# Split-weight matmuls of a decoder step: high part first, low part by VectorE alone

## The chip, the cores and the metric

The kernel runs as one program on the 8 cores of one Trainium2 chip. Cores 0 to 3 are one die, cores 4 to 7 the other. The metric is the device time of the slowest core in microseconds (us); lower is better. Each core works on its own 64 prompt tokens and one sample token, and reads all the weights itself. No core waits for another.

## The reference, cut to what matters

```python
def reference(...):                      # one layer, 2048 features, 512 prompt tokens, 8 sample tokens
    hn = rms_norm(hp, norm1_g)
    bg, cg, xc, q, k, v = split(hn @ w_in)               # 2048 x 4608
    cy = short_conv(pad(cg * xc), conv_w)                # 3 taps
    ao = attn_prompt(rope(q), rope(k), v, attn_sinks)    # window of 128, sinks
    hp = hp + concat(rms_norm(bg * cy), rms_norm(ao)) @ w_out     # 2048 x 2048
    hn = rms_norm(hp, norm2_g)
    hp = hp + (silu(hn @ w_gate) * (hn @ w_up)) @ w_down          # 2048 x 5632, 5632 x 2048
    return rms_norm(hp, final_norm_g), new caches ...
```

Everything is float32. The kernel multiplies in TensorE's reduced float32 type and keeps the accuracy by splitting: a number is a high part, rounded to that type, plus a low part, the remainder. A product x·w becomes x_hi·w_hi + x_lo·w_hi + x_hi·w_lo, three matmuls.

## The kernel before, in words

**Units.** All weights come as 184 units. A unit is four 128x512 tiles side by side (128x2048 numbers, 1 MB); the loops number them in the order of use: 36 of the input projection (units 0 to 3 for keys and values, which have two outputs, 4 to 11 queries, 12 to 35 the convolution's gates and value), 16 of the output projection (36 to 51), 88 of gate and up in 11 rounds of 8 (52 to 139), and 44 of the down projection (140 to 183). `LAST` is 183.

**The path of a unit.** SyncE issues its load into one of 10 `raw` buffers (L398 waits on `unit_done` until the unit ten before is finished). ScalarE rounds it to `w_hi`, one of 4 buffers (`hi`, L683, which waits for the unit four before). The remainder goes to `w_lo`: before the change, VectorE subtracts the first 1664 columns (`lo`, L974) and GpSimd the last 384 (`lo`, L1252). Then TensorE runs the unit (`unit`, L432 to L434): for each of the four tiles k the three matmuls hi·w_hi, hi·w_lo, lo·w_hi in a row. The last raises `unit_done`.

**Fineness.** `parts(n)` says in how many pieces ScalarE and VectorE make a unit's parts: 4 for unit 0 and for the last seven units (`QUARTERED`), 2 for the other units of the down projection but the last seven (`HALVED`), 1 elsewhere. `FINE` lists the units that are also loaded in four DMAs of 256 KB. `ALONE` lists the last eight, whose low part VectorE makes alone. In unit 0 GpSimd makes tile 1.

**The order of the other work** is written out by hand: each engine loops over the units n and does, after its part of unit n, what `if n == ...` names. On TensorE: transposes (L440, L450), the 16 one-column matmuls that sum the squares of the window's tokens (`sum_squares`, L470, after unit 4), scores and values, the sums over features (L539, after units 38 and 41). On VectorE: rotary embedding, maxima and sums of the softmax, the convolution's product `yc` (L1041, L1043), residuals. On GpSimd: the three taps of the convolution (`convolve`, L1266 to L1272) after its low part of units 27 and 37, and the DMAs of the new caches.

**The end.** After unit 183 the last 512 columns are squared on ScalarE, the root and its reciprocal are taken, VectorE and ScalarE scale the output and two DMAs store it.

## Time and profile before

| | |
|---|---|
| median of 3 runs | 605.48 us (605.31 to 605.97) |
| profiled execution | 613.77 us; span of its slowest core, core 3: 612.2 us; outside the span 1.6 us |
| spans of the cores in it | 605.8, 604.1, 611.9, 612.2 / 603.5, 602.8, 599.8, 601.9 us |
| mean granted TensorE clock | 0.975, 0.977, 0.944, 0.942 / 0.982, 0.989, 0.992, 0.987 |
| busy on core 3 | TensorE 578.0, VectorE 464.5, ScalarE 415.8, GpSimd 407.2 us |
| DMA on core 3 | 196.83 MB, mean 321 GB/s |

The span runs from a core's first to its last instruction. TensorE's busy time counts matmuls with modelled ends, which overlap: a busy share near 1 doesn't say that it runs at its peak, and the starts of successive matmuls are the better measure. The DMA share is that of the core's 16 DMA engines. The granted clock is a share of 2.4 GHz. "idle before <-releaser" is how long an engine sat still before an instruction, and which instruction or transfer ended it.

### The profile page before, as it was taken

To read this page: it belongs to the slowest core of one execution; us is meant where nothing else is said; L and a number is where in the kernel's file an instruction comes from. 1 tells how busy PE (TensorE), PEld (TensorE's weight loads), DVE (VectorE), ACT (ScalarE), POOL (GpSimd) and SP (SyncE) were. 2 spreads that over 40 slices of the span, in tenths; PEclk is the share of its full clock that TensorE was granted. 3 is DMA by queue.
4 is the path that set the end of the run, shared out by engine and by line. 5 is a ranking of instruction groups with operands and counts; after the bars stand their busy time and mean duration, and the time that the engine had idled before them with its cause. 6 is when DMAs were issued, how large, how long until landed. Compare 5 with 4: busy or idle time off the path is not lost.

```text
span 612.2 us, 8161 instructions; the slowest of 8 cores (599.8 to 612.2 us)
## 1 busy us (share of the span) xinstructions
PE 578.0 (94%) x2528; PEld 345.3 (56%) x2528; DVE 464.5 (76%) x396; ACT 415.8 (68%) x422; POOL 407.2 (67%) x204
## 2 busy tenths in 40 slices
PE   4999999999899999999999999998999899999995
PEld 3675666566565656556655555554555456555552
DVE  3749986976669989787666666666667998989894
ACT  4956666876758887777666666666666777666673
POOL 1564663694868699999898888888887534355200
PEclk9977888888879999999999999999999899999998
DMA  8999999997989999999999999999999999999991
GB/s 229 335 341 337 336 328 339 338 322 249 317 261 298 329 337 340 345 343 335 338 340 343 341 343 332 333 341 341 340 344 343 329 341 339 340 341 345 329 310 46
DMA packets 29861, 196.83 MB, mean 321 GB/s; under 512 B 3636, under 2 KB 4318, under 8 KB 6652
## 3 DMA queue, kind: packets, MB, share of 16 engines
q1 hardware_dynamic: 29150, 195.32, 95.0%
q0 software_dynamic: 304, 0.69, 0.3%
q8 instruction: 22, 0.36, 0.2%
q10 hardware_dynamic: 366, 0.31, 0.2%
q14 instruction: 19, 0.16, 0.1%
HBM read 195.08 MB, written 1.21 MB: 321 GB/s over the span
## 4 chain that ended last, share of the span: by engine, by line
PE 58%; DMA 28%; DVE 4%; ACT 3%; issue 3%; POOL 2%; SPq 0%; DVEq 0%; ACTq 0%; POOLq 0%
PE bank L432 18%; PE bank L434 18%; PE bank L433 18%; DMA raw<-w_ff_in 15%; DMA raw<-w_down_in 11%; ACT w_hi L683 3%; DVE w_lo L974 2%; DMA raw<-w_in_in 2%; POOL w_lo L1252 1%; POOL taps L1266 1%; PE bank L440 1%; PE bank L470 1%; DVE f_tok L1128 0%; PE bank L539 0%; DVE score L1080 0%
## 5 line engine op out<-in xcount | busy, mean ns | idle before, releaser
L1252 POOL TENSOR_TENSOR w_lo<-raw,w_hi 128x384 fp32r<-128x384 f32 (+1 forms) x176 | 388.5, 2216 | 170.6 <-ACT w_hi L683 169.4
L974 DVE TENSOR_TENSOR w_lo<-raw,w_hi 128x1664 fp32r<-128x1664 f32 (+2 forms) x244 | 405.7, 1692 | 115.8 <-ACT w_hi L683 113.6
L683 ACT ACTIVATE w_hi<-raw 128x2048 fp32r<-128x2048 f32 (+2 forms) x245 | 357.4, 1485 | 137.1 <-DMA raw<-w_ff_in 62.4
L432 PE MATMUL bank<-w_hi,hn_hi 128*67 128x512 f32 x352 | 139.4, 396 | 3.3 <-DVE w_lo L974 2.8
L434 PE MATMUL bank<-w_hi,hn_lo 128*67 128x512 f32 x352 | 138.5, 393 | 0.0
L433 PE MATMUL bank<-w_lo,hn_hi 128*67 128x512 f32 x352 | 138.1, 392 | 0.0
L432 PE MATMUL bank<-w_hi,f_hi 128*67 128x512 f32 x176 | 70.6, 401 | 3.2 <-DVE w_lo L974 2.0
L432 PE MATMUL bank<-w_hi,x_hi 128*67 128x512 f32 (+1 forms) x160 | 71.1, 444 | 1.9 <-DVE w_lo L974 1.8
L432 PEld LDWEIGHTS bank<-w_hi,hn_hi 128*67 128x67 f32 x352 | 48.2, 137 | 42.8 <-issue 13.0
L434 PE MATMUL bank<-w_hi,x_lo 128*67 128x512 f32 (+1 forms) x160 | 70.1, 438 | 0.0
L433 PE MATMUL bank<-w_lo,x_hi 128*67 128x512 f32 (+1 forms) x160 | 70.0, 438 | 0.0
L433 PE MATMUL bank<-w_lo,f_hi 128*67 128x512 f32 x176 | 69.8, 397 | 0.0
L434 PE MATMUL bank<-w_hi,f_lo 128*67 128x512 f32 x176 | 69.7, 396 | 0.0
L434 PEld LDWEIGHTS bank<-w_hi,hn_lo 128*67 128x67 f32 x352 | 48.2, 137 | 33.1
L433 PEld LDWEIGHTS bank<-w_lo,hn_hi 128*67 128x67 f32 x352 | 48.4, 137 | 29.7
L432 PEld LDWEIGHTS bank<-w_hi,f_hi 128*67 128x67 f32 x176 | 24.4, 138 | 22.0 <-issue 6.7
L432 PEld LDWEIGHTS bank<-w_hi,x_hi 128*67 128x67 f32 (+1 forms) x160 | 26.4, 165 | 18.1 <-issue 4.0
L434 PEld LDWEIGHTS bank<-w_hi,x_lo 128*67 128x67 f32 (+1 forms) x160 | 26.3, 164 | 16.5 <-issue 1.0
L433 PEld LDWEIGHTS bank<-w_lo,x_hi 128*67 128x67 f32 (+1 forms) x160 | 26.4, 165 | 15.0 <-issue 0.8
L434 PEld LDWEIGHTS bank<-w_hi,f_lo 128*67 128x67 f32 x176 | 24.4, 139 | 16.8 <-issue 0.6
L433 PEld LDWEIGHTS bank<-w_lo,f_hi 128*67 128x67 f32 x176 | 24.5, 139 | 15.8 <-issue 0.7
L432 PE MATMUL bank<-w_hi,mo_hi 128*67 128x512 f32 x64 | 27.1, 424 | 2.3 <-POOL w_lo L1252 1.7
(165 smaller groups left out, 305.8 us busy)
## 6 DMA issues: line engine op xcount, KB each, us to landing
raw<-w_ff_in SPq DMA_DIRECT2D x88, 1024.0 KB, 21.1
raw<-w_down_in SPq DMA_DIRECT2D x42, 1024.0 KB, 23.3
raw<-w_in_in SPq DMA_DIRECT2D x35, 1024.0 KB, 14.5
raw<-w_out_in SPq DMA_DIRECT2D x16, 1024.0 KB, 6.9
raw<-w_down_in SPq DMA_DIRECT2D x8, 256.0 KB, 21.7
x_t<-x_t_in SPq DMA_DIRECT2D x4, 390.0 KB, 10.2
raw<-w_in_in SPq DMA_DIRECT2D x4, 256.0 KB, 7.3
y_out<-x_blk SPq DMA_DIRECT2D x1, 325.0 KB
```

The lines of the kernel that those rows point to most:

```text
L432: mm(out, hi, w[0], start=first and k == 0, stop=False)
L433: mm(out, hi, w[1], start=False, stop=False)
L434: done = mm(out, lo, w[0], start=False, stop=last and k == UK - 1)
L440: done = pe.transpose(o, src[0:rows, P * i:P * i + P], ident[0:rows, 0:rows])
L470: done = mm(ss1_ps, x_t[:, k, 0:WINDOW], ones[:, :], start=k == 0, stop=k == KT - 1)
L683: act.activation(w_hi[:, n % SPLIT, cols], raw[:, n % RAW, cols], ACT.Copy).then_inc(s.hi_made, 1)
L974: dve.tensor_tensor(w_lo[:, n % RAW, cols], raw[:, n % RAW, cols], w_hi[:, n % SPLIT, cols].bitcast(F32), ALU.subtract).then_inc(s.lo_made, 1)
L1252: pool.tensor_tensor(w_lo[:, n % RAW, cols], raw[:, n % RAW, cols], w_hi[:, n % SPLIT, cols].bitcast(F32), ALU.subtract).then_inc(s.lo_poo ...
L1266: pool.tensor_tensor(taps[:, tap, :, :], u[:, four, tap:tap + BLK], w, ALU.mult).then_inc(s.pool_step, step.up())
```

## The change

1. TensorE runs a unit in another order. `high(k)` is the two matmuls per output with `w_hi`, and waits for `hi_made`; `low(k)` is the one with `w_lo`, and waits for `lo_made`. A unit made in four parts runs high(0), high(1), low(0), high(2), low(1), high(3), low(2), low(3). Any other unit runs its eight (in units 0 to 3: sixteen) high matmuls first and then the low ones.
2. GpSimd makes no low parts but tile 1 of unit 0. VectorE makes all 2048 columns. `N_POOL`, `N_DVE` and `ALONE` are gone. What was in GpSimd's loop stands in a row; the load of `g16` waits for `unit_done`.
3. Unit 1 is loaded in four DMAs and made in four parts.
4. The 16 one-column matmuls of `sum_squares` are run four at a time after units 2, 3, 4 and 5.

```diff
-N_POOL = 384
-N_DVE = UNIT - N_POOL
...
-ALONE = range(LAST - 7, U_END)
-FINE = (0, LAST - 1, LAST)
+FINE = (0, 1, LAST - 1, LAST)
...
-    return UK if n == 0 or n in QUARTERED else 2 if n in HALVED else 1
+    return UK if n <= 1 or n in QUARTERED else 2 if n in HALVED else 1
...
             def unit(n, outs, a_hi, a_lo, k0, first, last, ready=None):
 
-                for k in range(UK):
+                def high(k):
                     if ready:
                         pe.wait_ge(ready, k0 + k + 1)
+                    if k * parts(n) % UK == 0:
+                        pe.wait_ge(s.hi_made, hi_parts(n, k))
+                    w = w_hi[:, n % SPLIT, k_part(k)]
+                    for out, cols in outs:
+                        mm(out, a_hi[:, k0 + k, cols], w, start=first and k == 0, stop=False)
+                        mm(out, a_lo[:, k0 + k, cols], w, start=False, stop=False)
+
+                def low(k):
                     if n == 0 and k == POOL_TILE:
                         pe.wait_ge(s.lo_pool, 1)
                     elif k * parts(n) % UK == 0:
                         pe.wait_ge(s.lo_made, lo_parts(n, k))
-                    if k == N_DVE // CHUNK and n and n not in ALONE:
-                        pe.wait_ge(s.lo_pool, n + 1)
-                    w = [w_hi[:, n % SPLIT, k_part(k)], w_lo[:, n % RAW, k_part(k)]]
                     for out, cols in outs:
-                        hi, lo = a_hi[:, k0 + k, cols], a_lo[:, k0 + k, cols]
-                        mm(out, hi, w[0], start=first and k == 0, stop=False)
-                        mm(out, hi, w[1], start=False, stop=False)
-                        done = mm(out, lo, w[0], start=False, stop=last and k == UK - 1)
+                        done = mm(out, a_hi[:, k0 + k, cols], w_lo[:, n % RAW, k_part(k)], start=False,
+                                  stop=last and k == UK - 1)
+                    return done
+
+                behind = 1 if parts(n) == UK else UK - 1
+                for k in range(UK):
+                    high(k)
+                    if k >= behind:
+                        low(k - behind)
+                for k in range(UK - behind, UK):
+                    done = low(k)
                 done.then_inc(s.unit_done, 1)
...
-                if n == 4:
-                    sum_squares()
+                if 2 <= n < 2 + KT // UK:
+                    sum_squares(n - 2)
...
-                    end = CHUNK * k + UNIT // parts(n)
-                    if n and n not in ALONE:
-                        end = min(end, N_DVE)
-                    cols = slice(CHUNK * k, end)
+                    cols = slice(CHUNK * k, CHUNK * k + UNIT // parts(n))
...
-            for n in range(U_END):
-                if n not in ALONE:
-                    lo(n)
...
+            convolve(0)
+            convolve(1)
+            pool.dma_start(t["u"], u[:, :, :]).then_inc(s.stored, 16)
+
+            pool.wait_ge(s.unit_done, U_FF + 8)
+            pool.dma_start(g16[:, :], t["g_fin"]).then_inc(s.gf_in, 16)
```

**TensorE, one unit of gate and up.** The matmuls of the second such unit, before; `hn_hi` and `hn_lo` are the token side, `bank` the accumulator:

```order
L432 MATMUL bank<-w_hi,hn_hi 67x512 [waits hn2_lo,lo_made]
L433 MATMUL bank<-w_lo,hn_hi 67x512
L434 MATMUL bank<-w_hi,hn_lo 67x512
L432 MATMUL bank<-w_hi,hn_hi 67x512 [waits hn2_lo]
L433 MATMUL bank<-w_lo,hn_hi 67x512
L434 MATMUL bank<-w_hi,hn_lo 67x512
L432 MATMUL bank<-w_hi,hn_hi 67x512 [waits hn2_lo]
L433 MATMUL bank<-w_lo,hn_hi 67x512
L434 MATMUL bank<-w_hi,hn_lo 67x512
L432 MATMUL bank<-w_hi,hn_hi 67x512 [waits hn2_lo,lo_pool]
L433 MATMUL bank<-w_lo,hn_hi 67x512
L434 MATMUL bank<-w_hi,hn_lo 67x512
```

And the same unit in the changed kernel:

```order
L425 MATMUL bank<-w_hi,hn_hi 67x512 [waits hn2_lo,hi_made]
L426 MATMUL bank<-w_hi,hn_lo 67x512
L425 MATMUL bank<-w_hi,hn_hi 67x512 [waits hn2_lo]
L426 MATMUL bank<-w_hi,hn_lo 67x512
L425 MATMUL bank<-w_hi,hn_hi 67x512 [waits hn2_lo]
L426 MATMUL bank<-w_hi,hn_lo 67x512
L425 MATMUL bank<-w_hi,hn_hi 67x512 [waits hn2_lo]
L426 MATMUL bank<-w_hi,hn_lo 67x512
L434 MATMUL bank<-w_lo,hn_hi 67x512 [waits lo_made]
L434 MATMUL bank<-w_lo,hn_hi 67x512 x3
```

The count is the same, twelve. The first eight wait for ScalarE alone, and the wait for GpSimd is gone.

**GpSimd, from the second tap computation on.** Before:

```order
L1252 TENSOR_TENSOR w_lo<-raw,w_hi 128x384 [waits hi_made] x10
L1266 TENSOR_TENSOR taps<-u,par 128x268 [waits u_placed,yc_made]
L1266 TENSOR_TENSOR taps<-u,par 128x268 x2
L1269 TENSOR_TENSOR taps<-taps 128x268 [waits pool_step]
L1272 TENSOR_TENSOR taps<-taps 128x268 [waits pool_step]
L1295 DMA u_out<-u 128x552
L1252 TENSOR_TENSOR w_lo<-raw,w_hi 128x384 [waits hi_made] x23
```

In the changed kernel:

```order
L1265 TENSOR_TENSOR taps<-u,par 128x268 [waits u_placed,yc_made]
L1265 TENSOR_TENSOR taps<-u,par 128x268 x2
L1268 TENSOR_TENSOR taps<-taps 128x268 [waits pool_step]
L1271 TENSOR_TENSOR taps<-taps 128x268 [waits pool_step]
L1292 DMA u_out<-u 128x552
L1295 DMA g<-g_fin_in 16x128 [waits unit_done]
```

The taps stand behind nothing but their own inputs, and no low part stands behind the taps.

## Rows read from the trace of the kernel before

**Rows 1.** The view of the cores: span, mean granted clock.

```profile
core 0: 605.8 us, clock 0.975
...
core 3: 612.2 us, clock 0.942
core 4: 603.5 us, clock 0.982
...
core 6: 599.8 us, clock 0.992
```

**Rows 2.** Windows of 40 us, core 0; the last three columns: clock, DMA share, GB/s.

```profile
core 0: us, PE busy (x) PEld busy (x) DVE busy (x) ACT busy (x) POOL busy (x), PEclk, DMA share, GB/s
160.00:200.00 40.00, 39.02 (x187) 24.05 (x187) 33.45 (x33) 28.71 (x30) 27.71 (x14) 0.92 0.93 304
...
280.00:320.00 40.00, 40.00 (x179) 23.83 (x176) 26.59 (x17) 26.22 (x17) 35.83 (x14) 1.00 1.00 339
```

**Rows 3.** The same window of cores 4 and 6, in this order.

```profile
160.00:200.00 40.00, 39.02 (x187) 24.11 (x187) 34.16 (x33) 29.63 (x31) 27.78 (x14) 0.93 0.95 305
...
160.00:200.00 40.00, 39.03 (x189) 23.68 (x188) 34.84 (x39) 30.23 (x33) 28.17 (x14) 0.99 1.00 333
```

**Rows 4.** Windows of 5 us, core 0.

```profile
5.00:10.00 5.00, 1.71 (x6) 1.29 (x7) 1.45 (x3) 3.46 (x6) 0.00 (x0) 1.00 0.93 238
...
45.00:50.00 5.00, 5.00 (x15) 3.18 (x16) 2.84 (x9) 2.24 (x3) 1.00 (x1) 0.50 1.02 352
105.00:110.00 5.00, 3.10 (x14) 1.80 (x13) 4.72 (x9) 4.50 (x13) 0.91 (x2) 0.84 1.02 346
155.00:160.00 5.00, 1.86 (x12) 1.03 (x10) 2.47 (x3) 2.06 (x6) 4.70 (x7) 0.96 1.00 321
160.00:165.00 5.00, 5.00 (x23) 3.43 (x23) 5.00 (x6) 4.27 (x4) 2.62 (x2) 0.50 0.99 337
165.00:170.00 5.00, 5.00 (x21) 2.88 (x20) 3.75 (x3) 2.12 (x2) 4.25 (x2) 0.86 0.45 146
```

**Rows 5.** A window of 5 us, core 6.

```profile
45.00:50.00 5.00, 5.00 (x23) 2.99 (x22) 4.52 (x11) 3.53 (x3) 2.03 (x2) 1.00 1.00 342
```

**Rows 6.** Timeline of core 0: start, length, engine, line, operation, idle before.

```profile
41.23 4.74 PE L470 MATMUL bank<-ones,x_t 128*128 128x1 f32 x32
...
150.28 5.12 POOL L1266 TENSOR_TENSOR taps<-u,par 128x268 f32<-128x268 f32 x3
...
157.35 0.42 DVE L1041 TENSOR_TENSOR yc<-bank,taps 128x256 f32<-128x256 f32 x1 [3.04 <-POOL taps L1272]
...
158.87 0.42 PE L432 MATMUL bank<-w_hi,mo_hi 128*67 128x512 f32 x1 [3.14 <-POOL w_lo L1252]
```

**Rows 7.** Groups by line and form, core 0: count, busy us, mean ns.

```profile
L974 DVE TENSOR_TENSOR w_lo<-raw,w_hi 128x1664 fp32r<-128x1664 f32 x139 | 287.5, 2083 | 96.8 <-ACT w_hi L683 95.1 <-DVE q_r L1008 0.3 <-DVE yc L1043 0.3
...
L974 DVE TENSOR_TENSOR w_lo<-raw,w_hi 128x512 fp32r<-128x512 f32 x31 | 19.2, 684 | 0.9 <-ACT w_hi L683 0.9
```

**Rows 8.** Timeline of core 0: one low part in the softmax stage.

```profile
105.31 1.88 DVE L974 TENSOR_TENSOR w_lo<-raw,w_hi 128x1664 fp32r<-128x1664 f32 x1
```

**Rows 9.** Timeline of core 0, the end.

```profile
576.08 0.41 PE L432 MATMUL bank<-w_hi,f_hi 128*67 128x512 f32 x1 [1.01 <-DVE w_lo L974]
...
584.20 2.20 ACT L683 ACTIVATE w_hi<-raw 128x512 fp32r<-128x512 f32 x4 [0.85 <-DMA raw<-w_down_in]
586.65 6.93 ACT L683 ACTIVATE w_hi<-raw 128x512 fp32r<-128x512 f32 x12 [0.26 <-DMA raw<-w_down_in]
...
597.84 0.40 PE L433 MATMUL bank<-w_lo,f_hi 128*67 128x512 f32 x1
598.07 0.39 PE L434 MATMUL bank<-w_hi,f_lo 128*67 128x512 f32 x1
```

**Rows 10.** Core 3: two successive matmuls at clock 0.81, and a window of 40 us.

```profile
100.08 0.43 PE L432 MATMUL bank<-w_hi,x_hi 128*67 128x512 f32 x1
100.34 0.43 PE L433 MATMUL bank<-w_lo,x_hi 128*67 128x512 f32 x1
...
120.00:160.00 40.00, 40.00 (x189) 25.02 (x188) 29.30 (x29) 31.28 (x43) 29.84 (x17) 0.81 0.88 290
```

More of the change, by code:

```diff
@@ L130, in lo_parts @@
 def lo_parts(n, k=UK - 1):
-    before = sum(parts(m) - (m == 0) for m in range(n))
-    return before + ((1, 1, 2, 3)[k] if n == 0 else k * parts(n) // UK + 1)
+    if n == 0:
+        return (1, 1, 2, 3)[k]
+    return sum(parts(m) for m in range(n)) - 1 + k * parts(n) // UK + 1
 class Semaphores:
@@ L462, in spread_gain, with sum_squares @@
                 done.then_inc(s.gf_spread, 1)
-            def sum_squares():
+            def sum_squares(c):
                 pe.wait_ge(s.ones_made, 2)
-                for k in range(KT):
-                    if k % UK == 0:
-                        pe.wait_ge(s.x_squared, k // UK + 1)
+                pe.wait_ge(s.x_squared, c + 1)
+                for k in range(UK * c, UK * c + UK):
                     done = mm(ss1_ps, x_t[:, k, 0:WINDOW], ones[:, :], start=k == 0, stop=k == KT - 1)
-                done.then_inc(s.ss1_done, 1)
+                if c == KT // UK - 1:
+                    done.then_inc(s.ss1_done, 1)
             def turn_keys():
@@ L679, in hi @@
                     elif k == 0:
-                        landed = (n - sum(f % RAW == n % RAW for f in FINE if f < n)) // RAW + 1
-                        act.wait_ge(s.raw_in[n % RAW], 16 * landed)
+                        act.wait_ge(s.raw_in[n % RAW], 16 * (n // RAW + 1 - sum(f % RAW == n % RAW for f in FINE if f < n)))
                     cols = slice(CHUNK * k, CHUNK * k + size)
@@ L1247, in _ @@
             pool.memset(ss[:, :], 0.0).then_inc(s.pads_zeroed, 1)
-            def lo(n):
-                cols = slice(N_DVE, UNIT) if n else k_part(POOL_TILE)
-                pool.wait_ge(s.hi_made, hi_parts(n) if n else hi_parts(n, POOL_TILE))
-                pool.tensor_tensor(w_lo[:, n % RAW, cols], raw[:, n % RAW, cols],
-                                   w_hi[:, n % SPLIT, cols].bitcast(F32), ALU.subtract).then_inc(s.lo_pool, 1)
             def convolve(h):
@@ L1272, in convolve @@
                 pool.tensor_tensor(taps[:, 0, :, :], taps[:, 0, :, :], taps[:, 2, :, :], ALU.add).then_inc(s.cy_made, 1)
-            for n in range(U_END):
-                if n not in ALONE:
-                    lo(n)
-                if n == 10:
-                    pool.wait_ge(s.state_in, 16)
-                    pool.tensor_copy(u[:, :, SMP:SMP + 2], state[:, :, :]).then_inc(s.state_placed, 1)
-                if n == 12:
-                    pool.wait_ge(s.k_roped, 4)
-                    pool.dma_start(t["k_new"], k_r[0:BLK, 1, :]).then_inc(s.stored, 16)
-                    pool.wait_ge(s.v_made, 2)
-                    pool.dma_start(t["v_new"], v[0:BLK, 1, :]).then_inc(s.stored, 16)
-                    pool.wait_ge(s.kc_in, 16)
-                    pool.dma_start(t["kc_old"], kc[:, :, 0:WINDOW]).then_inc(s.stored, 16)
-                    pool.wait_ge(s.vc_in, 16)
-                    pool.dma_start(t["vc_old"], vc[:, :]).then_inc(s.stored, 16)
-                if n == 27:
-                    convolve(0)
-                if n == 37:
-                    convolve(1)
-                    pool.dma_start(t["u"], u[:, :, :]).then_inc(s.stored, 16)
-                if n == U_FF + 8:
-                    pool.dma_start(g16[:, :], t["g_fin"]).then_inc(s.gf_in, 16)
@@ new lines, in _ @@
+            tile = k_part(POOL_TILE)
+            pool.wait_ge(s.hi_made, hi_parts(0, POOL_TILE))
+            pool.tensor_tensor(w_lo[:, 0, tile], raw[:, 0, tile], w_hi[:, 0, tile].bitcast(F32), ALU.subtract
+                               ).then_inc(s.lo_pool, 1)
+            pool.wait_ge(s.state_in, 16)
+            pool.tensor_copy(u[:, :, SMP:SMP + 2], state[:, :, :]).then_inc(s.state_placed, 1)
+            pool.wait_ge(s.k_roped, 4)
+            pool.dma_start(t["k_new"], k_r[0:BLK, 1, :]).then_inc(s.stored, 16)
@@ new lines, in _ @@
+            pool.wait_ge(s.v_made, 2)
+            pool.dma_start(t["v_new"], v[0:BLK, 1, :]).then_inc(s.stored, 16)
+            pool.wait_ge(s.kc_in, 16)
+            pool.dma_start(t["kc_old"], kc[:, :, 0:WINDOW]).then_inc(s.stored, 16)
+            pool.wait_ge(s.vc_in, 16)
+            pool.dma_start(t["vc_old"], vc[:, :]).then_inc(s.stored, 16)
+            convolve(0)
+            convolve(1)
+            pool.dma_start(t["u"], u[:, :, :]).then_inc(s.stored, 16)
+            pool.wait_ge(s.unit_done, U_FF + 8)
```

## The prediction

> **What bounds the kernel now.** I read first the view of the cores, then the windows. The profiled execution took 613.77 us because cores 2 and 3 had a lower clock (core 3: 612.2 us at 0.942) than the rest [rows 1]; the three runs gave 605.31 to 605.97. Outside the span lie 613.77 - 612.2 = 1.6 us, so a core that ends such a run spans about 603.9 us. That is between core 4 (603.5) and core 0 (605.8) here, and I make the sum on these two. Core 6 needs only 599.8 [rows 1]: what it doesn't have is the first thing to find.
>
> The windows of 40 us say what bounds all cores. In the stage of gate and up the DMA share is 1.00 at 339 GB/s [rows 2]. A unit of 128 x 2048 x 4 bytes, 1.05 MB, lands every 3.09 us. Successive matmuls start 0.23 us apart at full clock [rows 9], so twelve take 2.76 us. TensorE is the faster of the two by 0.33 us per unit, and the transfers set the time, as long as no load has to wait for a buffer. There are 10 buffers; TensorE may fall behind by several units before a load is held up.
>
> It does so once. From 160 to 200 us core 0 gets 304 GB/s and core 4 305, where core 6 gets 333 [rows 2, 3]. In 165 to 170 us core 0's DMA share is 0.45, at 146 GB/s [rows 4]. A transfer that isn't made there is never made up, since the DMA is full before and after. Core 0 loses 40 x (339 - 304) / 339 = 4.1 us, core 4 4.0 us, core 6 0.7 us. Core 6 ends 6.0 us before core 0: over half of it is this hole.
>
> The windows of 5 us say why TensorE is late there. Two things stand out on core 0. From 41.23 us on it runs the 32 passes of the one-column sums for 4.74 us [rows 6], and the clock in the next 5 us is 0.50, the lower of its levels, 1.2 GHz [rows 4]: 2.5 us of work lost. Core 6 has 1.00 in the same window [rows 5]. Then at 155.7 us TensorE waits 3.14 us for GpSimd's low part of unit 38 [rows 6], which stands behind the 5.12 us of taps [rows 6]; after that wait the clock is 0.50 again for 5 us [rows 4], another 2.5 us. The hole follows at once. Together TensorE is 2.5 + 3.1 + 2.5 = 8.1 us late, about twice the hole.
>
> Last, the end. The final matmul starts at 598.07 us, 13.9 us after ScalarE got the fourth unit from the end at 584.20 [rows 9]. From 576.08, where TensorE waited 1.01 us for VectorE, it never stops [rows 9]: the end is TensorE's backlog, not the transfers.
>
> **The change part by part.** *Matmuls.* Their number, shapes and stationary loads stay: 0 us by themselves.
>
> *High part first.* In mid-kernel a unit that has just landed is finished earlier, since eight matmuls (1.84 us) run while VectorE subtracts; the transfers hide that, and the gain is 0. At the end it counts. TensorE can start a unit when its first quarter of high part is there. For the fourth unit from the end that is 584.20 + 0.55 (2.20 us for four quarters) = 584.8 us [rows 9]; from there 4 x 2.76 = 11.0 us of matmuls lead to 595.8. Before, the last one ended at 598.07 + 0.39 = 598.5. The third from the end, ready at 587.2, gives 595.5, so the fourth decides. I take 2.5 us of the 2.7, for a last low part that is a little late. Bounds: at least the 1.01 us wait of 576.08 is gone, at most 2.7.
>
> *GpSimd's low parts go.* The 3.14 us wait goes with the loop that put unit 38's low part behind the taps. The taps themselves start when u is placed, and with less beside them; VectorE waits 3.04 us for them before its product at 157.35 [rows 6], and ScalarE's next high part stands behind that product. I expect most of this to go too. What is late next is VectorE itself, below.
>
> *VectorE takes 2048 columns instead of 1664.* An undisturbed subtraction of 1664 columns took 1.88 us [rows 8] and one of 512 0.684 us [rows 7], so a column costs (1880 - 684) / 1152 = 1.04 ns and 2048 cost 2.28 us. The mean of the 139 with 1664 columns was 2.083 us [rows 7], since GpSimd's own subtraction ran beside them. So a unit costs VectorE 0.20 us more than the mean and 0.40 us more than an undisturbed one. 2.28 is under 3.09: cover is there, except in the softmax stage, where VectorE is busy 4.72 of 5 us and TensorE already stands 1.9 us [rows 4]. Some nine units there make 9 x 0.40 = 3.6 us more for VectorE, against 1.84 us of high matmuls that no longer wait for it. I take 1 us more of standing; the bounds are 0 and 1.8. It is hidden by the 10 buffers as long as the other 8.1 us are gone.
>
> *Sums spread.* The same 32 passes in four groups of some 1.2 us between full units. The clock was 0.50 after 4.7 us of them; I take it that 1.2 us don't bring it down: 2.5 us of TensorE's time back, between 0 and 2.5. The root of the sum comes after unit 5 instead of 4, at a time that TensorE reaches earlier.
>
> *Unit 1 in quarters.* Three more DMAs on SyncE, and 256 KB pieces. In 5 to 10 us, with such pieces and token tiles, the rate was 238 GB/s [rows 4]; if unit 1 went at it, its 1.05 MB would take 4.4 instead of 3.1 us. Bounds 0 and 1.3 us; I take 0.3, since most of that window is the start of the queues.
>
> *The sum.* The hole closes, 4.1 us on core 0 and 4.0 on core 4; the end gains 2.5; unit 1 costs 0.3. Core 0: 605.8 + 1.6 - 4.1 - 2.5 + 0.3 = 601.1. Core 4: 603.5 + 1.6 - 4.0 - 2.5 + 0.3 = 598.9. Core 6: 599.8 + 1.6 - 0.7 - 2.5 + 0.3 = 598.5. From the median of the runs, whose slowest core lies between 0 and 4, it is 605.48 - 6.3 = 599.2. I leave 0.3 us for a hole that doesn't close on every core, and say **599.5 us**, 1.0% less.
>
> **The rivals.** *The hole stays; only the end gains.* VectorE becomes what TensorE stands behind. The 1.9 us at 105 us grow by the full 1.8, the clock falls for 5 us as it did after the 3.14 us wait, and TensorE is 1.8 + 2.5 = 4.3 us later there, half of the 8.1 us won. Or the rate in that stage is low for a reason on the memory's side: cores 0 and 4, on different dies, dip alike. Against it: core 6 passed the same stage at 333 GB/s, with a clock that hadn't fallen at 45 us. Time: 605.48 - 2.5 + 0.3 = 603.3.
>
> *Nothing to see.* The reordering is idle where the low part is always ready, and at the end TensorE starts no earlier, because the fourth unit from the end isn't the one that decides. Then 605.5, give or take 1.2. Rows 9 speak against it: ScalarE waited 0.85 us for the transfer of that unit, and TensorE had matmuls without a stop from 576.08 us on.
>
> *Slower: the denser matmuls bring the clock of 0.81.* On core 3 matmuls start 0.26 us apart at 0.81, so twelve take 3.16 us, over the 3.09 of a transfer, and its DMA fell to 290 GB/s from 120 to 160 us [rows 10]. Core 3 ended 6.4 us after core 0 [rows 1] by it. If fewer pauses of TensorE bring this clock to cores that were spared, the time is 613.8 less the end's 2.5 and less the 3.1 us of the wait, about 608. It decides once it holds for the 150 us in which the backlog grows; shorter, the buffers take it. For it: cores 2 and 3, and they weren't busier than the others. Against it: in the stage of gate and up TensorE is busy 40.00 of 40 us at 1.00 [rows 2].
>
> The Trainium skill (TensorE: Matmul & The Clock Gate, Part 1) says that a die goes to 13/16 of the clock once three of its cores run dense matmuls, for as long as they do. By that rule all units would take 3.16 us, 188 x 3.16 = 594 us with some 26 us around them, 620 in all, before and after alike. The rows of core 0 at 1.00 in its densest stage don't follow it here.
>
> **How the numbers follow.** A difference under 0.2%, 1.2 us, can't be told from none. The forecast has 0.62, alone between 597.5 and 601.5; the hole that stays 0.20 (602 to 604.2); nothing to see 0.08; slower 0.08; better than 597.5, if every core passes like core 6 with the full 2.7, 0.02. Faster by over 0.2% is 0.62 + 0.20 + 0.02 = 0.84. The range from 597.0 to 603.9 leaves out the slower case, no change, and the edge of the second.
>
> **What would show it.** In the changed profile on cores of full clock: no window of 5 us at 0.50 after the one-column sums or near 155 us; no DMA share under 0.9 between 150 and 200 us; subtractions of 2048 columns at 2.28 us, all alike; the last matmul some 11 us after ScalarE gets the fourth unit from the end, not 14. Cores of full clock would lie within some 2 us of each other. I am wrong if the windows from 160 to 200 us still show 305 GB/s, if TensorE's waits for VectorE around 105 us exceed 4 us, or if the backlog at the end is as long as before.

## The result, and the profile after

Against runs of the kernel before on the same chip, the changed kernel takes 0.9936 of the time, 95% interval 0.9915 to 0.9956. Its median is 604.82 us (603.87 to 607.17, 20 runs), that of the kernel before 607.54 (605.31 to 618.83, 20 runs). The forecast was 599.5, with a range of 597.0 to 603.9: the sign is right, the size is not. Even the ratio flatters the change: the runs before contain more executions in which some core's mean granted clock was under 0.965 (33 of 70 in two later comparisons, 3 of 24 for the change), so below I compare only executions in which all eight cores were above it ("full-clock executions"). In those the change is worth 1.2 ± 0.5 us on one chip (606.2 to 605.0) and 0.7 ± 0.6 us on another (604.3 to 603.6); the mean span of a core falls by 1.5 ± 0.4 and 1.4 ± 0.3 us. Throughout, ± is twice the standard error over executions.

The view of the cores after the change:

```profile
core 0: 602.4 us, clock 0.987
...
core 4: 599.9 us, clock 0.948
core 5: 600.8 us, clock 0.944
core 6: 603.5 us, clock 0.988
```

The profiled execution took 605.47 us. Core 6 has become the slowest, at full clock, and core 4, with a clock of 0.81 for about 160 us, is not: in rows 1 the order was the other way round.

The windows of 40 us of core 0, then the first of them for cores 4 and 6 (last three columns: clock, DMA share, GB/s), against [rows 2, 3]:

```profile
160.00:200.00 40.00, 37.24 (x179) 22.39 (x178) 37.23 (x40) 30.66 (x38) 0.00 (x0) 1.00 1.00 337
280.00:320.00 40.00, 35.58 (x156) 20.65 (x154) 30.75 (x17) 25.79 (x15) 0.00 (x0) 1.00 1.00 341
...
160.00:200.00 40.00, 39.39 (x172) 24.01 (x171) 33.19 (x33) 26.39 (x32) 0.00 (x0) 0.81 1.00 337
...
160.00:200.00 40.00, 37.01 (x172) 22.06 (x172) 36.98 (x40) 30.56 (x38) 0.00 (x0) 1.00 1.00 340
```

304 and 305 GB/s have become 337, even on core 4 at clock 0.81. TensorE now stands 4.4 us of 40 in the stage of gate and up (35.58 busy), where before it never stood (40.00 in [rows 2]). The hole is closed on every core (335 to 340 GB/s).

The windows of 5 us, core 0, against [rows 4]:

```profile
45.00:50.00 5.00, 5.00 (x23) 3.00 (x22) 4.17 (x16) 3.46 (x2) 0.00 (x0) 1.00 0.98 347
...
95.00:100.00 5.00, 3.44 (x16) 1.85 (x15) 4.69 (x8) 4.99 (x15) 0.00 (x0) 1.00 1.01 347
100.00:105.00 5.00, 3.44 (x18) 1.93 (x17) 4.41 (x10) 4.17 (x11) 0.00 (x0) 1.00 0.98 344
...
155.00:160.00 5.00, 5.00 (x30) 3.18 (x29) 3.91 (x3) 3.52 (x2) 0.00 (x0) 1.00 1.02 321
160.00:165.00 5.00, 5.00 (x29) 3.15 (x28) 3.55 (x3) 3.87 (x3) 0.00 (x0) 1.00 1.00 311
165.00:170.00 5.00, 3.63 (x16) 1.98 (x15) 4.55 (x7) 3.88 (x4) 0.00 (x0) 1.00 0.96 339
```

Both falls of the clock to 0.50 are gone, and in the softmax stage TensorE stands 3.1 us in two windows, 1.2 us more than the 1.9 of [rows 4] (the same 1.2 us over the whole stretch from 90 to 120 us). The waits of TensorE on core 0 (total, times, longest) name what is late now: VectorE's token tile `f_tok` and its low part. GpSimd is named nowhere:

```profile
PE bank L450 <- DVE f_tok L1134: 17.6, 11, 3.1
...
PE bank L434 <- DVE w_lo L980: 5.1, 7, 1.6
```

VectorE's low parts by form (core 6; count, busy us, mean ns): 2048 columns take 2.30 us, for which 2.28 was estimated from [rows 7, 8].

```profile
L980 DVE TENSOR_TENSOR w_lo<-raw,w_hi 128x2048 fp32r<-128x2048 f32 x138 | 316.5, 2302 | 80.8 <-ACT w_hi L692 79.3 <-DVE q_r L1014 0.3 <-DVE yc L1049 0.3
```

So each local step in the middle came as forecast, and the gain did not. What grew stands in the view of the DMA issues (KB each, and median time from issue to landing). Core 0 before, then core 0 after:

```profile
raw<-w_ff_in SPq DMA_DIRECT2D x88, 1024.0 KB, 20.4
```

```profile
raw<-w_ff_in SPq DMA_DIRECT2D x88, 1024.0 KB, 22.6
```

The bytes flow at the same 339 to 341 GB/s, yet a load lands later after its issue. To see why, I took from the trace the landing of each unit piece by piece. Each load raises its semaphore 16 times, once for each of 16 parts, and the unit counts as landed with the last. The 16 increments lie apart: the spread below is last minus first. The Trainium skill (DMA: Bandwidth & Descriptors, Why a DMA increments its semaphore by 16 and not by 1) says that a DMA runs on up to 16 engines that finish independently, and that only the full 16 means that all data has landed; the increments in this trace agree, with 11 us between the first and the last of one unit at the end of core 0. I call what brings one part an engine. The trace doesn't say which engine raised which increment, so that it is the same engine that comes last from unit to unit is a reading and not shown.

Worked out from these increments (us; means over the cores of the profiled execution whose clock was above 0.965; "mean" is that of a unit's 16 parts, "last" the part that completes it; the last whole unit is the third from the end):

```
kernel            unit 61        last whole unit         span   span minus
                  mean   last    mean   last   spread           last landing
before            209.6  210.9   581.0  584.7    6.7     603.0   18.3
after             207.4  211.4   578.4  583.9    9.4     601.3   17.4
```

At unit 61, just behind the hole, the mean part lands 2.2 us earlier than before, and the last part no earlier at all. At the end it is 2.6 us against 0.8. Part of this was there ahead of the hole: at unit 40 the changed kernel's mean part already lands 0.6 us later than before, and its last part 1.7 us. From unit 40 to unit 61 the mean part takes 69.1 us before and 66.3 after, the last part 68.1 and 66.9. So the hole cost the mean part 2.8 us and the last part 1.2. It stopped mostly the engines that were ahead; the slowest one, on which every unit waits, had a lag to work off meanwhile.

The end, timeline of core 0, against [rows 9]:

```profile
571.09 0.68 DVE L1146 TENSOR_TENSOR h<-bank,h 67x512 f32<-67x512 f32 x1
571.95 0.68 DVE L1149 TENSOR_TENSOR x_blk<-h,bank 67x512 f32<-67x512 f32 x1 [0.17 <-DVE h L1146]
...
575.05 0.65 PE L434 MATMUL bank<-w_lo,f_hi 128*67 128x512 f32 x2 [0.48 <-DVE w_lo L980]
...
582.15 2.20 ACT L692 ACTIVATE w_hi<-raw 128x512 fp32r<-128x512 f32 x4 [0.74 <-DMA raw<-w_down_in]
583.83 0.39 PE L425 MATMUL bank<-w_hi,f_hi 128*67 128x512 f32 x1
584.66 3.77 ACT L692 ACTIVATE w_hi<-raw 128x512 fp32r<-128x512 f32 x7 [0.31 <-DMA raw<-w_down_in]
...
594.49 0.63 PE L434 MATMUL bank<-w_lo,f_hi 128*67 128x512 f32 x2
```

From ScalarE's 582.15 to TensorE's last matmul (595.1) it is 13.0 us. Before it was 598.46 - 584.20 = 14.3. The forecast had 11.6. TensorE is without a stop from 575.54 on: 84 matmuls, seven units, 19.6 us. The fourth unit from the end is therefore begun not when its first quarter is ready (582.7) but 36 matmuls after 575.54, at 583.83, 1.1 us later. What set TensorE back last is VectorE's two residual sums at 571.09 and 571.95: they push the low part of the eighth unit from the end back, and TensorE waits for it until 575.05.

### The profile page after: what moved, and what is told of

Its sections match the earlier page's. It is cut to its first block, busy times and chain, and to the rows that moved or that the text cites. A ratio compares the mean times of both kernels' runs of the same rounds, so it can differ in the third digit from the quotient of the medians.

```text
span 603.5 us, 7906 instructions; the slowest of 8 cores (599.8 to 603.5 us)
## 1 busy us (share of the span) xinstructions
PE 558.9 (93%) x2528; PEld 331.3 (55%) x2528; DVE 478.8 (79%) x399; ACT 416.2 (69%) x425; POOL 21.0 (3%) x29
## 4 chain that ended last, share of the span: by engine, by line
PE 41%; DMA 40%; DVE 5%; issue 5%; SPq 4%; ACT 3%; DVEq 0%; ACTq 0%
DMA raw<-w_ff_in 20%; PE bank L434 13%; PE bank L425 13%; PE bank L426 13%; DMA raw<-w_down_in 12%; DMA raw<-w_in_in 8%; ACT w_hi L692 3%; DVE w_lo L980 3%; SPq L401 2%; SPq L399 1%; DVE f_tok L1134 1%; PE bank L450 1%; SPq L394 0%; DVE score L1086 0%; DVE stat L1092 0%
## 5 line engine op out<-in xcount | busy, mean ns | idle before, releaser
L980 DVE TENSOR_TENSOR w_lo<-raw,w_hi 128x2048 fp32r<-128x2048 f32 (+2 forms) x247 | 425.5, 1750 | 105.1 <-ACT w_hi L692 103.5
L434 PE MATMUL bank<-w_lo,hn_hi 128*67 128x512 f32 x352 | 96.6, 396 | 0.2 <-DVE w_lo L980 0.2
L425 PE MATMUL bank<-w_hi,x_hi 128*67 128x512 f32 (+1 forms) x160 | 64.9, 406 | 0.0
L426 PE MATMUL bank<-w_hi,x_lo 128*67 128x512 f32 (+1 forms) x160 | 63.9, 399 | 0.0
L434 PE MATMUL bank<-w_lo,f_hi 128*67 128x512 f32 x176 | 51.6, 395 | 1.0 <-DVE w_lo L980 1.0
L434 PE MATMUL bank<-w_lo,x_hi 128*67 128x512 f32 (+1 forms) x160 | 43.9, 396 | 4.0 <-DVE w_lo L980 3.9
L434 PEld LDWEIGHTS bank<-w_lo,x_hi 128*67 128x67 f32 (+1 forms) x160 | 22.2, 144 | 20.8 <-issue 8.4
L425 PEld LDWEIGHTS bank<-w_hi,x_hi 128*67 128x67 f32 (+1 forms) x160 | 23.2, 145 | 13.4 <-issue 0.8
L426 PEld LDWEIGHTS bank<-w_hi,x_lo 128*67 128x67 f32 (+1 forms) x160 | 23.3, 146 | 13.0 <-issue 0.4
L426 PE MATMUL bank<-w_hi,mo_lo 128*67 128x512 f32 x64 | 25.1, 392 | 0.0
```

Source lines behind the costliest of these rows:

```text
L425: mm(out, a_hi[:, k0 + k, cols], w, start=first and k == 0, stop=False)
L426: mm(out, a_lo[:, k0 + k, cols], w, start=False, stop=False)
L434: done = mm(out, a_hi[:, k0 + k, cols], w_lo[:, n % RAW, k_part(k)], start=False, stop=last and k == UK - 1)
L980: dve.tensor_tensor(w_lo[:, n % RAW, cols], raw[:, n % RAW, cols], w_hi[:, n % SPLIT, cols].bitcast(F32), ALU.subtract).then_inc(s.lo_made, 1)
```

## The experiments

Three theories say why the gain is small. **T1**: the 16 DMA engines share one rate, and the fast ones run ahead with later units' bytes, so that holding them back lets the slow one finish earlier. **T2**: the slowest engine's progress is its own; a hole costs the others, and closing it gives little. **T3**: the landings aren't what holds the gain back. Beside them, the change is taken apart: which part closes the hole, and what the order, unit 1 and the sums are worth.

All numbers of full-clock executions stand in one table; order_only and flight2 had no such execution. The first difference is that of the mean span of a core, the second that of the whole time, both against before on the same chip, so they can be compared down the column. The landing columns are as above, from the one profiled execution, and can be compared within a chip only:

```
run             chip  span  whole time   unit 61      last whole unit     span minus
                                         mean  last   mean  last  spread  last landing
again            A    -1.5  -1.2 +- 0.5  207.2 210.8  578.7 583.4   8.9   17.3
flight4          A    -2.2  -2.2 +- 1.0  207.3 210.7  579.0 582.8   5.4   16.9
flight6          A    -1.5  -1.4 +- 0.5  207.5 210.9  579.2 583.5   8.5   17.0
before_flight4   A    -0.2  -0.3 +- 1.2  209.6 210.8  581.4 585.2   5.5   18.1
dve_only         B    -0.9  -0.9 +- 1.4  206.4 209.5  576.6 581.2   9.0   18.5
sums_only        B    +1.1  +0.7 +- 1.1  209.9 211.2  580.4 583.8   6.2   18.2
old_order        B    -0.8  -1.1 +- 1.2  206.7 210.1  577.0 582.1   9.4   17.8
change_2         C    -1.4  -0.7 +- 0.6  206.5 210.0  576.9 582.2   9.3   17.2
old_order_2      C    -0.6  -0.3 +- 0.6  206.7 210.1  576.9 581.8   9.0   18.2
unit1_whole      C    -1.6  -1.5 +- 0.6  206.2 209.9  576.6 582.3  10.4   17.2
drain100         C    +1.9  +3.5 +- 0.7  206.8 210.2  582.8 585.2   4.0   17.0
whole_flight4    D    -3.2  -3.5 +- 0.8  206.4 209.4  577.0 580.5   5.3   16.8
whole_late4      D    -3.1  -3.3 +- 0.9  206.2 209.9  577.2 581.0   5.4   16.8
dve_order        D    -1.8  -1.9 +- 0.7  206.2 210.1  576.4 582.2  10.6   17.4
whole_flight3    E    +0.7  +2.0 +- 2.1  213.6 215.5  594.4 596.1   2.6   16.8
whole_late3      E    -2.2  -2.0 +- 1.2  210.2 214.0  589.6 591.1   2.4   16.7
```

The differences of the mean span are good to 0.3 to 0.4 us on chips A and C (before_flight4 0.7), to 0.5 to 0.8 on B and D, to 1.5 and 0.6 on E. On chip B only 4 executions of the kernel before, and 3 of dve_only, were of full clock. Chip E is slower for every kernel (609.5 us mean span before, against 600.7 to 602.3).

**Limits on the loads under way.** *again* is the changed kernel. The edit of *flight4*, in SyncE's loop over units; *flight6* has 6 for 4, *before_flight4* is the same in the kernel before:

```diff
                 if n >= RAW:
                     sp.wait_ge(s.unit_done, n - RAW + 1)
+                if n >= 4:
+                    m = n - 4
+                    if m in FINE:
+                        sp.wait_ge(s.part_in[m][UK - 1], 16)
+                    else:
+                        sp.wait_ge(s.raw_in[m % RAW], 16 * (m // RAW + 1 - sum(f % RAW == m % RAW for f in FINE if f < m)))
```

> The changed kernel as it is, as the measure for the runs beside it. It should repeat: 0.992 to 0.996 of the kernel before. The time from issue to landing of a unit's load in the gate and up stage should again be above that of before (22.6 to 23.0 us against 20.4 to 21.6), and the last whole unit should land at about 584 to 586 us.

> The changed kernel, but SyncE issues a unit's load only once the unit four before it has landed, so that four loads at most are under way. Theory 1, the 16 DMA engines share one rate, and with nothing that holds them together the fast ones run ahead with bytes of later units, so that each unit lands late: here the issue-to-landing time falls to about 4 x 3.1 = 12.4 us, the last unit lands 3 to 5 us earlier than in the changed kernel, and the ratio to before is 0.985 to 0.990. Theory 2, the slowest of the 16 engines has a rate of its own that nothing here changes: landings at the end come at the same time, ratio 0.992 to 0.996 as for the change. Theory 3, the lag of landings isn't the cause at all: also 0.992 to 0.996, but with the landings earlier and the end as before.

> The same with six loads under way at most. Theory 1: between the changed kernel and the run with four, 0.987 to 0.992, issue to landing about 18.5 us. Theories 2 and 3: 0.992 to 0.996.

> The kernel before, with the same limit of four loads under way. Its hole from 160 to 200 us stays, and so does its wait for GpSimd. Theory 1: the landings at the end come 2 to 3 us earlier than before, ratio 0.993 to 0.998. Theories 2 and 3: 1.000 to 1.004, since a hole can no longer be covered by loads that are already under way.

Ratios: again 0.9938 [0.9898, 0.9978], flight4 0.9945 [0.9909, 0.9981], flight6 0.9948 [0.9910, 0.9987], before_flight4 1.0007 [0.9948, 1.0066]. With four, the landing time falls just as set (core 0, view of the DMA issues):

```profile
raw<-w_ff_in SPq DMA_DIRECT2D x88, 1024.0 KB, 12.4
```

The spread stops at 5.4 us, and the spans come 0.7 ± 0.4 us under the changed kernel's; the ratios, 0.9945 against 0.9938, don't show it. T1 had wanted 3 to 5 us. With six nothing shows, nor in the kernel before, where the hole had kept the spread small anyway. The last landing comes 0.6 us earlier, and what follows it is 0.4 us shorter, too little to judge T3 by; that the span follows the landings is shown by drain100 below, against T3. T1 is wrong in size, its sign rests on the 0.7 us here and on the later runs, and mostly T2 holds.

**One part of the change alone.** *order_only* is the kernel before with the new `unit()`, which waits for GpSimd's part ahead of the fourth low matmul. *dve_only* drops `N_DVE` and GpSimd's `lo()` and keeps the rest. *sums_only* has the spread sums alone. *old_order* is the changed kernel with this loop:

```diff
-                behind = 1 if parts(n) == UK else UK - 1
                 for k in range(UK):
-                    high(k)
...
+                    w = [w_hi[:, n % SPLIT, k_part(k)], w_lo[:, n % RAW, k_part(k)]]
+                    for out, cols in outs:
+                        hi, lo = a_hi[:, k0 + k, cols], a_lo[:, k0 + k, cols]
+                        mm(out, hi, w[0], start=first and k == 0, stop=False)
+                        mm(out, hi, w[1], start=False, stop=False)
+                        done = mm(out, lo, w[0], start=False, stop=last and k == UK - 1)
```

> The kernel before with nothing but the new order of a unit's matmuls; GpSimd keeps its 384 columns, unit 1 and the sums stay. Theory A, the order is worth only the end: the hole from 160 to 200 us stays (300 to 310 GB/s on core 0), the wait near 155 us for GpSimd's low part is shorter by at most the 1.8 us of eight matmuls, and from the landing of the last unit to the end of the span it takes 1.3 to 1.5 us less (19.2 us on core 0 before, 17.8 in the changed kernel); ratio 0.997 to 0.999. Theory B, the order alone takes the lateness of TensorE away: hole at 325 GB/s or more, ratio 0.993 to 0.996.

> The kernel before, but VectorE makes all 2048 columns of the low part and GpSimd none (but for unit 0); old order, unit 1 whole, sums in one block. Theory A, GpSimd's wait and the fall of the clock after it made most of the hole: 160 to 200 us at 325 GB/s or more, no clock of 0.50 at 155 us, the one at 45 us stays; the end takes as long as before; ratio 0.997 to 0.999. Theory B, without the new order VectorE becomes what TensorE stands behind in the softmax stage: TensorE busy under 3.1 of 5 us in more than one window from 90 to 120 us, the hole stays or grows, ratio 1.000 to 1.003.

> The kernel before with the sums of squares spread over units 2 to 5 and nothing else. By the prediction the clock of 0.50 from 45 to 50 us goes, TensorE is 2.5 us less late of its 8.1, and the hole narrows by about 1 us on core 0 (313 GB/s from 160 to 200 us). If core 6, which had no such fall of the clock, tells what it is worth, the hole nearly closes (333 GB/s). Ratio 0.997 to 1.000 in the first case, 0.994 to 0.997 in the second if a closed hole is worth what the mean bytes say, 0.996 to 0.998 if only the slowest of the 16 DMA engines counts.

> The changed kernel with the order of matmuls of before. Theory A, the order is worth only the end: no hole, and from the landing of the last unit to the end 1.3 to 1.5 us more than in the changed kernel; ratio to before 0.995 to 0.998. Theory B, the order is what makes VectorE's 2048 columns bearable: a hole from 150 to 200 us comes back (310 GB/s), ratio 0.999 to 1.003.

Ratios: 0.9936 [0.9879, 0.9993], 0.9998 [0.9937, 1.0059], 0.9876 [0.9855, 0.9898] and 0.9848 [0.9823, 0.9873]. The table decides here: the 0.9876 of sums_only is 605.5 against 604.8 us in full-clock executions. The time of order_only stays open; from the last landing to the end its eight cores took 16.8 us in the mean, 1.5 less than before, as expected under A, but at a clock of 0.94.

The windows decide. dve_only, core 0 (the hole), then core 6 with the clock at 0.51 after the sums' block:

```profile
160.00:200.00 40.00, 37.93 (x188) 22.98 (x187) 37.34 (x40) 31.73 (x39) 0.00 (x0) 1.00 0.99 334
...
45.00:50.00 5.00, 5.00 (x14) 2.69 (x13) 4.26 (x14) 1.96 (x2) 0.38 (x1) 0.51 0.99 344
160.00:200.00 40.00, 37.88 (x188) 22.96 (x187) 37.05 (x36) 30.44 (x40) 0.00 (x0) 1.00 1.00 336
```

order_only, core 0's wait for GpSimd's low part, and the hole on core 6:

```profile
157.07 0.46 PE L438 MATMUL bank<-w_lo,mo_hi 128*67 128x512 f32 x1 [1.17 <-POOL w_lo L1266]
...
160.00:200.00 40.00, 38.63 (x177) 23.73 (x176) 33.75 (x34) 28.17 (x33) 32.51 (x16) 0.81 0.93 304
```

sums_only, core 0, then the window of 40 us of core 7:

```profile
45.00:50.00 5.00, 5.00 (x25) 3.18 (x26) 3.27 (x10) 4.36 (x5) 1.19 (x2) 1.00 1.00 347
160.00:200.00 40.00, 39.02 (x184) 23.50 (x184) 34.94 (x34) 30.23 (x34) 29.18 (x13) 0.96 0.97 326
...
160.00:200.00 40.00, 39.03 (x185) 24.00 (x184) 33.43 (x33) 29.31 (x31) 28.17 (x14) 0.91 0.92 296
```

VectorE's 2048 columns alone close the hole on all eight cores (333 to 338 GB/s), even on a core whose clock fell after the sums: theory A, GpSimd's wait, with the fall of the clock behind it, made it. The order alone leaves a hole of 293 to 321 GB/s, and a wait of 1.17 us for GpSimd on core 0 where it had been 3.14; but order_only had a clock of about 0.80 here, so this run doesn't tell what the order does to the hole at full clock. With the sums alone spread the clock from 45 to 50 us is 1.00 on all eight cores (on cores 0 and 3 it falls once later, from about 54 us), and the hole stays: core 0's 326 GB/s is the best of them, the other seven have 296 to 323, where the cores of full clock before had 304 to 333. So the fall of the clock after the sums didn't make the hole, and there is no gain in time (+1.1 ± 0.6 us of the mean span). For old_order there is no hole, 342 GB/s on core 0, as theory A has it; the 1.3 to 1.5 us more behind the last landing didn't come, as 17.8 us are 0.4 over the changed kernel on its own chip.

**Order, unit 1, and a hole made on purpose, on one chip.** *change_2* and *old_order_2* repeat two kernels. *unit1_whole* and *drain100*:

```diff
-FINE = (0, 1, LAST - 1, LAST)
+FINE = (0, LAST - 1, LAST)
...
-    return UK if n <= 1 or n in QUARTERED else 2 if n in HALVED else 1
+    return UK if n == 0 or n in QUARTERED else 2 if n in HALVED else 1
```

```diff
+                if n == 100:
+                    m = n - 1
+                    sp.wait_ge(s.raw_in[m % RAW], 16 * (m // RAW + 1 - sum(f % RAW == m % RAW for f in FINE if f < m)))
```

> The changed kernel once more, for the three beside it on this chip. Mean span of the cores at full clock 0.8 to 1.8 us under that of the kernel before, time from the landing of the last whole unit to the end 17.2 to 17.6 us against 18.2 to 18.5.

> The changed kernel with the order of matmuls of before, beside the changed kernel on one chip. If the new order is worth what the end of the changed kernel shows, the landings come at the same time and from there to the end it takes 0.4 to 1.1 us more (17.8 to 18.4); spans 0.4 to 1.1 us over those of the changed kernel. If the order is worth nothing or costs something, the spans are equal or lower, and so is what TensorE still has to do after the last landing.

> The changed kernel with unit 1 as one load and in one part, as before. If its quarters cost 0.4 to 0.7 us of all later landings (143.9 us for the 16 engines' mean of unit 40 with them, 143.2 without, on one chip), landings and spans come 0.4 to 0.7 us earlier. If the quarters save TensorE time early that anything later rests on: a new pause of TensorE before 20 us, and spans equal or longer. Ratio to before 0.001 lower in the first case.

> The changed kernel, but SyncE issues the load of unit 100 only once unit 99 has landed, with nothing behind it in the queues: a hole made on purpose at about 310 us. Theory 2, only the slowest of the 16 DMA engines counts: the fast ones lose their whole lead there (6 to 8 us of spread, so some 4 to 6 us of mean bytes, and the fill of the queue), yet the last landing at the end is only 1 to 3 us later, and the spread there is 4 to 6 us instead of 9. Theory of the prediction, bytes not moved in a hole are never made up: all landings 4 to 6 us later, spread unchanged.

Ratios: change_2 0.9958 [0.9921, 0.9995], old_order_2 0.9972 [0.9938, 1.0007], unit1_whole 0.9955 [0.9917, 0.9994], drain100 1.0041 [1.0007, 1.0074].

The order is worth 0.8 ± 0.4 us of the mean span, and 1.0 us of the 18.2 between the last landing and the end: the two agree. In the whole time it is 0.3 ± 0.6 us, which shows nothing. Unit 1 in quarters costs 0.2 ± 0.3 us of the mean span, less than the 0.4 to 0.7 expected (whose unit 40, at 143.9 and 143.2 us, is unit 41 as units are numbered here), and the last landings come at the same time; the whole time with unit 1 whole is 602.8 against 603.6 us.

drain100 is the clearest run. The hole is there, windows of 10 us on core 0, then core 1:

```profile
320.00:330.00 10.00, 10.00 (x45) 5.96 (x44) 8.73 (x5) 6.32 (x4) 0.00 (x0) 1.00 0.56 203
...
320.00:330.00 10.00, 9.04 (x43) 5.38 (x42) 8.67 (x7) 7.40 (x7) 0.00 (x0) 1.00 0.35 129
```

Against change_2 the mean part of the last whole unit lands 5.9 us later, the last part 3.0, and the spread is 4.0 instead of 9.3. About half of what the mean says is lost costs nothing. The mean span is 3.3 ± 0.4 us longer than change_2's: it follows the last landing, which T3 denies. The prediction's rule, that such bytes are never made up, had wanted 4 to 6 us with the spread unchanged.

The increments say where the 3.0 us arise. At unit 104, four units behind the wait, the last part lands 3.2 us later than in change_2 and the mean part 6.6; at units 120 and 140 the last part is 2.9 and 3.0 us later. So it is all lost at the hole itself, and in the rest of the kernel the slowest engine neither loses more nor wins any back, though the others are only 1 to 4 us ahead of it there. The cores differ by it: unit 99's last part lands between 325.2 us (core 0) and 329.8 (core 1), unit 104's between 342.7 (core 0) and 350.7 (core 3), and they end between 597.7 and 606.5. This spread between cores was not foreseen; it makes up 0.9 of the 4.2 us that the whole time is over change_2's (3.5 over before's).

**How far to hold the fast engines back.** The last six runs: *flight2* and *whole_flight4* (with unit 1 whole) have 2 and 4 in the limit, *whole_late4* has `if n >= 150:`, *dve_order* is unit1_whole with the sums in one block; then *whole_flight3* and *whole_late3* (`if n >= 165:`, a limit of 3), in the manner of:

```diff
+                if n >= 150:
+                    m = n - 4
```

> The changed kernel with two loads under way at most. If the engines share a rate and the lead of the fast ones slows the slow one, the spread falls to about 3 us and the last landing at the end comes 1.5 to 2.5 us earlier than in the changed kernel. If the slowest engine has a rate of its own, the last landing stays within 0.5 us and the 16 engines' mean comes to 1.5 us before it. If two loads, 6.2 us of transfers, leave an engine without work at each landing: DMA share under 0.95 throughout and spans over 605 us.

> Unit 1 whole and four loads under way at most, the two edits that each ended 0.2 to 0.7 us earlier in the mean span of the full-clock cores. If they add: 2.0 to 2.4 us under the kernel before in the mean span, and 1.5 to 2.5 us in the whole time, whose slowest core gains from a smaller spread between cores (1.2 us instead of 1.5). If the limit's 0.7 us was an accident of the runs: 1.4 to 1.6 us under before, as with unit 1 whole alone.

> Unit 1 whole, and the limit of four loads only from unit 150 on. At unit 150 the fast engines are some 8 us ahead and are held back to 5. If holding them back speeds the slow one at once, the last landing comes 0.5 to 1 us earlier than without limit and the span as in the run that has the limit throughout. If the gain builds up over the whole kernel: as unit 1 whole without limit, or up to 1 us longer.

> The changed kernel with unit 1 whole and with the sums of squares in one block, as before: VectorE's 2048 columns and the new order alone. If the clock's fall after the block is covered by the 10 buffers once GpSimd's wait is gone (VectorE's columns alone left no hole though core 6 had 0.51 from 45 to 50 us there): 1.4 to 1.6 us under before in the mean span, as with the sums spread, with a clock near 0.5 at 40 to 50 us on some cores. If the sums carry part of the gain: 0.3 us or more less gained, and a DMA share under 0.98 from 160 to 200 us on the cores whose clock fell.

> Unit 1 whole and three loads under way at most. If the queues hold out with 9.3 us of transfers: spread 3 to 4 us, last landing 0.5 to 1 us earlier than with four, span 3.5 to 4.5 us under before. If an engine is without work now and then, as with two (311 GB/s): rate 325 to 335 GB/s, and 5 to 20 us longer than with four.

> Unit 1 whole and a limit of three loads from unit 165 on, the last tenth of the kernel. If holding the fast engines back hands their share to the slow one at once: spread at the end 3 to 4 us, span 3 to 4 us under before, as with four from unit 150 on or a little better. If three starve the queues: the loss of the last tenth alone, 0.5 to 2 us, eats the gain.

Ratios: flight2 1.0975 [1.0932, 1.1017], whole_flight4 0.9944 [0.9928, 0.9961], whole_late4 0.9948 [0.9931, 0.9964], dve_order 0.9973 [0.9958, 0.9989], whole_flight3 1.0047 [1.0014, 1.0080], whole_late3 0.9929 [0.9884, 0.9974].

With two loads under way (core 0, window of 40 us) the share stays under 1 and 10% of the time is lost; a spread of 1.4 us doesn't help:

```profile
280.00:320.00 40.00, 34.98 (x151) 19.68 (x149) 28.96 (x15) 23.57 (x14) 0.00 (x0) 1.00 0.95 311
```

Three throughout also lose: 327 GB/s in that window on core 0, where whole_late3 on the same chip, not yet limited, has 336, and a mean span 2.8 ± 1.4 us over whole_late3's. Four is the turning point. Four with unit 1 whole is the best kernel here, 601.2 us in full-clock executions against 604.7 before, with whole_late4 level with it at 601.4; the 3.2 us of the mean span are more than the 2.0 to 2.4 expected. The cores with the shortest and the longest span:

```profile
core 2: 595.7 us, clock 0.988
...
core 4: 598.9 us, clock 0.985
```

The cores lie closer together: in its executions the slowest is 1.5 us above the mean of the eight, 2.1 us before. The limit from unit 150 on does as much as the limit throughout: against dve_order, on the same chip and differing by the sums too, 1.3 ± 0.4 and 1.5 ± 0.6 us. So the slow engine does gain while the others are held back, T1's part. Three loads in the last tenth alone bring the spread to 2.4 us and cost nothing that can be seen (-2.2 ± 0.6 against before), but no more comes of it. dve_order differs from the full change with unit 1 whole by the sums alone. It gains 1.8 ± 0.6 us against 1.6 ± 0.3 on another chip: no gain of the spread sums shows in full-clock executions, though the clock of dve_order does fall to 0.50 on core 4 from 40 to 45 us.

## Why the prediction was wrong in size

*What bounds the kernel.* Right that the transfers do, and that TensorE's lateness near 155 us made the hole. GpSimd's wait, with the fall of the clock behind it, was the cause: without it dve_only has no hole on any core, which also speaks against the rival that the memory's side was slow there. The 2.5 us of lateness that the prediction gave to the clock after the sums had no part that shows: sums_only is without it from 45 to 50 us on every core and keeps the hole.

*The hole closes, 4.1 us.* This step failed, for two reasons. The term was read on cores with a deep hole; averaged over the cores of full clock the mean part of unit 61 lands only 2.2 us earlier (209.6 to 207.4), or 2.8 us counted from unit 40 on. And the rule behind it, that a transfer not made in the hole is never made up since "the DMA is full before and after", takes the mean of 16 engines for the one that completes a unit. The last part of unit 61 came at 210.9 before and 211.4 after; from unit 40 on it gained 1.2 us, and at the end 0.8 us were left. In drain100 5.9 us of mean bytes cost 3.0 us.

*The end gains 2.5 us.* The sign was right and the term mis-sized: 1.3 us on core 0 by the timelines, 0.8 ± 0.4 us by the two kernels on one chip that differ in the order alone. The forecast let TensorE start the fourth unit from the end as its high part came; but TensorE, without a stop from 575.54 on, was still 1.1 us behind with the three units ahead of it.

*Unit 1 in quarters, 0.3 us*: 0.2 ± 0.3 measured. *VectorE's 2048 columns*: 2.28 us forecast, 2.30 measured, and 1.2 us more standing in the softmax stage for the 1 us taken. *The clock after the sums*: it stays at 1.00, as taken, but gives no time.

*The sum.* -0.9 ± 0.6 for VectorE's columns (dve_only), -0.8 for the order, +0.2 for unit 1, 0 for the sums: -1.5, and -1.4 to -1.5 were measured in the mean span. That they agree so closely is in part luck, given the ± 0.6. In the forecast it was -6.3. A smaller error lies in the start: core 0 of the profiled execution (605.8 us) was treated as typical of full-clock cores, whose mean was 603.0. That the slowest of eight decides adds 2.0 to 2.4 us to the mean, before and after alike.

*The rivals.* The hole didn't stay. The median, 604.82, lies in the band of "nothing to see" (605.5, give or take 1.2), but not by its mechanism: the hole closed and the end gained. The slower case's clock of 0.81 did come, on cores 4 and 5 from about 110 to 270 us, longer than the 150 us of its condition. The transfers stayed at 337 GB/s, its price was not paid, and these two cores were not the slowest.

## What to carry to other kernels

A window's GB/s is the mean of all DMA engines, while a consumer waits for the last of them: before pricing a hole in the loads, look at the time between a load's first and last semaphore increments, since time that only the engines ahead lose doesn't count. With deep prefetch a limit on the loads under way can be worth as much as a closed hole: here four of 1 MB gave 0.7 to 1.5 us and the closed hole 0.9, and two or three throughout starved the queues. At the end of a kernel, follow the busy engine's last stop back, not the last transfers: the start of its backlog says how much an earlier start can give.

## What the runs showed of the hardware

The 16 parts of one load drift apart while the DMA share is 1.00: spread 5 us at 40 us and 11 us at the end (core 0 after), but 2.3 us at unit 61, right after the hole of before. The drift differs from core to core in one execution: at the last whole unit after the change 4.8 us on core 4 and 10.8 on core 6.

TensorE's clock fell after a pause. change_2, core 0: a wait of 2.36 us, and windows of 2 us in and after it.

```profile
396.19 0.68 PE L450 MATMUL bank<-ident,f_tok 67*128 67x67 f32 x4 [2.36 <-DVE f_tok L1134]
...
394.00:396.00 2.00, 0.00 (x0) 0.00 (x0) 2.00 (x3) 1.68 (x1) 0.00 (x0) 0.95 0.93 328
396.00:398.00 2.00, 1.81 (x8) 1.25 (x9) 2.00 (x1) 1.67 (x1) 0.00 (x0) 0.50 0.99 352
```

The new order has fewer and longer pauses. TensorE's waits for VectorE between 200 and 560 us, change_2 and then old_order_2, both core 0 (for the low part, `w_lo`, change_2 has one wait of 0.4 us):

```profile
PE bank L450 <- DVE f_tok L1134: 15.9, 8, 3.2
```

```profile
PE bank L436 <- DVE f_tok L1120: 10.4, 10, 1.5
PE bank L428 <- DVE w_lo L966: 5.4, 16, 0.8
```

The cores' mean clock is 0.981 to 0.990 with the new order and 0.993 to 0.998 with the old one. That the longer pauses are the reason fits the rows and is not tested. A cost of it doesn't show, since the new order's mean span is the shorter one.

The spread sums go with a higher clock. On chip B some core's mean clock was under 0.965 in 30 of 37 executions of before, dve_only and order_only, whose sums stand in one block, and in none of 12 of sums_only and old_order, whose sums are spread. Over all chips it was in 93 of 165 executions of kernels with the block and in 27 of 152 of those without (flight2 left out). sums_only, which differs from before by the sums alone, takes 605.3 us in the median on chip B, before 612.7. What in the block brings this isn't shown.
